# Selection rounds, key norms and output strips in another order, and two low halves subtracted on GpSimd

## The chip, the cores and the metric

The kernel runs on 1 core of a Trainium2 chip. The metric is the device time of one execution in microseconds (us). The profile is of one execution; the times of the runs are given with their median.

## The reference

Two model blocks in a row, each with 512 tokens of width 1024, all in fp32. Only the first matters here. It computes a shift, a scale and a gate from a condition vector, normalizes the input, and projects it with `w_in` to the inputs of two mixers:

```
h = rms_norm(x, norm_g) * (1 + scale) + shift
ssm_u, ssm_z, q, k, v, attn_z, q_idx, k_idx, w_idx = split(h @ w_in)
y_ssm  = s5_mixer(ssm_u, ...) * silu(ssm_z)
y_attn = dsa_mixer(q, k, v, q_idx, k_idx, w_idx, ...) * silu(attn_z)
x = x + gate * (concat(y_ssm, y_attn) @ w_out)
```

`s5_mixer` is a diagonal state space in 32 groups of 16 channels: u goes into 64 complex states per group, a scan runs over time, and the states give y; then `z = gelu(y)` and `z * sigmoid(z @ w_glu + b_glu)`. `dsa_mixer` scores every key for every query with an indexer (`q_idx`, `k_idx`, `w_idx`), keeps the 128 best causal keys of a query, and does softmax attention over those, with RMS-normalized q and k (8 heads of 64) and a bias by distance. The second block (retention, gated linear attention, window attention, feed-forward) is not touched by the change.

## The kernel before

**Products.** A product at fp32 precision is made of three faster ones: each weight tile w is split into `w_hi` (w rounded to the type of TensorE's fast path, a cast on ScalarE, `split_high`, L1211) and `w_lo` (w minus `w_hi`, a subtraction on VectorE, `split_low`, L1852), each activation likewise, and TensorE adds hi by hi, hi by lo and lo by hi. The weights come as a stream of tiles of 1024 rows by 256 columns through SyncE's queue into three raw slots; `w_lo` of a tile takes the place of the raw tile, and `w_hi` has two slots. Split tiles have numbers: 5 and 6 are q, 7 and 8 are k, 9 and 10 are v, 11 and 12 are `w_glu` (of half height), 13 and on `attn_z`. The high part of tile s waits until TensorE is done with tile s - 2; a product waits for the semaphore `w_low`, which counts the low parts. `ahead(gr)` splits the tile after that of group gr.

**Order of the work.** There is no scheduler: each engine has its program written out by hand, in order, and semaphores join them. An instruction that waits holds everything behind it on its engine. The stretch of the change goes from about 158 to 271 us of the span. In it TensorE runs, in this order: the last part of q, the first half of k (tile 7), the states' inputs, the second half, then tile 8, tile 9 and tile 10, each in two halves; between them small products of the state space and of the key norms; then the outputs of the state space (`toep`, `ga_`, `gb_`), their transposes, the GLU product, and the attention, whose first logits open the next stage.

**State space.** `states(half)` on VectorE (L2149 and the multiplications around it) turns the states' inputs, scans them and leaves `ga_`, `gb_`; at the end of the second half `state_ready` is set. `output_strip(q)` on TensorE makes a quarter of the strip of the impulse response in banks 5 and 6, at partitions 0 to 15; `strip_copy(q)` on ScalarE (L1373) takes it to SBUF and counts `strip_act`, two for a quarter; VectorE adds the skip term (L2170, `strip_ready`); GpSimd spreads the strip with eight DMAs into the matrix `toep` (L530). In the output stage each of 16 steps adds `cl_re` by `ga_`, `cl_im` by `gb_` and `toep` by `ut`, for two groups r, both into partitions 0 to 63 of a bank.

**Keys.** ScalarE squares each 128-column piece of k (`sq_ready`); `key_stats(c)` on TensorE sums the squares of a head, for all heads together into an 8 by 512 tile of bank 3; ScalarE takes the root (L1386) and VectorE the reciprocal (L2173); four products with the table `head_rows` (`sgb<-head_rows`) spread it over the partitions, and VectorE multiplies k with it (L2177, `k_ready`). The same for q works otherwise: `query_stats(c)` gives 128 by 32 numbers, one per token and head.

**Selection.** `select_keys(n)` on VectorE does n of 48 rounds, 16 for each of the query tiles 1, 2 and 3: MAX8 finds the eight largest of a row of scores (L2095), MATCH_REPLACE8 marks them as taken (L2096). The rows have 256, 384 and 512 scores in tiles 1, 2 and 3. The rounds are laid into VectorE's program between other work; all that the attention needs of a tile has to be done before its logits.

**After the output stage.** ScalarE copies the outputs, TensorE turns them, ScalarE applies GELU, VectorE makes the low parts (`y_lo`), and TensorE runs the GLU product, in the course of which VectorE does `ahead` for tiles 12 and 13, selection rounds, and the four products with the sigmoid. Then it adds `modv` and sets `mod_ready`, for which TensorE waits before the first logits.

## Time and profile before

| | us |
|---|---|
| median of 3 runs | 1565.63 (1564.47 to 1566.12) |
| the profiled execution | 1562.42 |
| its span in the profile | 1560.4 |
| TensorE busy | 1489.6 (95%) |
| VectorE busy | 857.8 (55%) |
| ScalarE busy | 601.4 (39%) |
| GpSimd busy | 20.7 (1%) |

The span is what the trace shows between the first and the last instruction; the execution's own time has 2.0 us around it. Busy shares are means over the whole program. The line numbers are those of the kernel before. The fp32 products that are not split (those of the state space and the norms) stand in the trace as two records for each instruction.

### The profile page before, as it was taken

Reading aid. Unit: us, or ns where it says so; the run is one execution under the profiler, and the core shown is the slowest. Engines: PE = TensorE matmul, PEld = TensorE weight load, DVE = VectorE, ACT = ScalarE, POOL = GpSimd, SP = SyncE. Lnnn points to the kernel's source line nnn. Section 1 sums busy time; section 2 is a strip of 40 time slices with the busy share of each in tenths; the row PEclk is TensorE's granted clock in tenths of the full one; section 3 lists DMA queues with packets and bytes.
Section 4 is the critical chain, followed back from the end, with each engine's and each line's share of the span. In section 5 each row is a group of like instructions: output and inputs, shape, how many; then the busy total and the mean of one; then the engine's idle time right before and its main releaser. Section 6 shows DMA issues by size and latency. Waiting matters only on the chain.

```text
span 1560.4 us, 19534 instructions
## 1 busy us (share of the span) xinstructions
PE 1489.6 (95%) x7920; PEld 1196.7 (77%) x7920; DVE 857.8 (55%) x1445; ACT 601.4 (39%) x912; POOL 20.7 (1%) x36
## 2 busy tenths in 40 slices
PE   4799998999999999999999999999997999999997
PEld 1575786667887788888888877888886888888886
DVE  5889797785636664333426444433447644444234
ACT  3334515565324654333426434432333322222220
POOL 0011010000000000000000000000000000000000
PEclk8799999999999999999999999999998999999998
DMA  8523254105331211212222212222231232322221
GB/s 320 184 86 80 80 126 149 55 1 189 135 108 57 79 55 55 81 59 81 112 98 91 81 55 81 81 84 105 102 141 70 93 107 83 109 83 100 102 95 55
DMA packets 24472, 152.39 MB, mean 98 GB/s; under 512 B 3472, under 2 KB 6080, under 8 KB 8112
## 3 DMA queue, kind: packets, MB, share of 16 engines
q1 hardware_dynamic: 21872, 137.43, 24.3%
q0 software_dynamic: 2512, 13.72, 3.2%
q8 instruction: 63, 1.03, 0.3%
q14 instruction: 25, 0.20, 0.0%
HBM read 144.55 MB, written 7.88 MB: 98 GB/s over the span
## 4 chain that ended last, share of the span: by engine, by line
PE 86%; DVE 9%; ACT 2%; issue 1%; DMA 1%; SPq 0%; DVEq 0%; ACTq 0%
PE bank L555 84%; DVE score L2115 1%; DMA xr<-xT 1%; PE bank L962 1%; ACT w_hi L1211 1%; DVE score L2096 1%; DVE w_lo L1852 1%; DVE small L2095 1%; PE bank L894 0%; DVE sv L1809 0%; DVE rstd L1883 0%; DVE w_lo L1861 0%; DVE tval L2059 0%; DVE y_lo L1878 0%; DVE rstd L1924 0%
## 5 line engine op out<-in xcount | busy, mean ns | idle before, releaser
L555 PE MATMUL bank<-h_hi,w_hi 128*128 128x512 f32 (+1 forms) x1104 | 441.0, 399 | 12.6 <-DVE h_lo L2618 7.8
L555 PE MATMUL bank<-h_hi,w_lo 128*128 128x512 f32 (+1 forms) x1120 | 438.7, 392 | 0.0
L555 PE MATMUL bank<-h_lo,w_hi 128*128 128x512 f32 (+1 forms) x1104 | 432.2, 391 | 0.0
L1852 DVE TENSOR_TENSOR w_lo<-w_raw,w_hi 128x2048 fp32r<-128x2048 f32 (+2 forms) x106 | 239.2, 2257 | 256.9 <-ACT w_hi L1211 255.4
L555 PEld LDWEIGHTS bank<-h_hi,w_hi 128*128 128x128 f32 (+1 forms) x1104 | 208.1, 188 | 70.5 <-issue 22.2
L1211 ACT CAST w_hi<-w_raw 128x2048 fp32r<-128x2048 f32 (+2 forms) x109 | 204.5, 1876 | 138.7 <-PE bank L555 135.8
L555 PEld LDWEIGHTS bank<-h_hi,w_lo 128*128 128x128 f32 (+1 forms) x1120 | 211.1, 188 | 45.8 <-issue 0.9
L555 PEld LDWEIGHTS bank<-h_lo,w_hi 128*128 128x128 f32 (+1 forms) x1104 | 208.3, 189 | 42.4 <-issue 1.2
L555 PE MATMUL bank<-y_hi,w_hi 128*128 128x512 f32 x272 | 109.8, 404 | 4.6 <-DVE y_lo L1878 4.6
L555 PE MATMUL bank<-y_lo,w_hi 128*128 128x512 f32 x272 | 106.8, 393 | 0.0
L555 PE MATMUL bank<-y_hi,w_lo 128*128 128x512 f32 x272 | 106.8, 393 | 0.0
L555 PE MATMUL bank<-w_hi,h_hi 128*128 128x256 f32 x352 | 102.0, 290 | 0.0
L555 PE MATMUL bank<-w_hi,h_lo 128*128 128x256 f32 x352 | 100.3, 285 | 0.0
L555 PE MATMUL bank<-w_lo,h_hi 128*128 128x256 f32 x352 | 100.2, 285 | 0.0
L1558 ACT ACTIVATE sgb<-bank 128x512 f32<-128x512 f32 x40 | 23.9, 598 | 150.9 <-PE bank L555 150.9
L555 PE MATMUL bank<-f_hi,w_lo 128*128 128x512 f32 (+1 forms) x220 | 76.2, 347 | 0.0
L555 PEld LDWEIGHTS bank<-w_hi,h_hi 128*128 128x128 f32 x352 | 68.2, 194 | 7.3 <-issue 7.3
L555 PE MATMUL bank<-f_hi,w_hi 128*128 128x512 f32 (+1 forms) x196 | 69.7, 356 | 0.0
L555 PE MATMUL bank<-f_lo,w_hi 128*128 128x512 f32 (+1 forms) x196 | 69.4, 354 | 0.0
L555 PEld LDWEIGHTS bank<-w_lo,h_hi 128*128 128x128 f32 x352 | 68.2, 194 | 0.0
L555 PEld LDWEIGHTS bank<-w_hi,h_lo 128*128 128x128 f32 x352 | 68.2, 194 | 0.0
L555 PEld LDWEIGHTS bank<-y_hi,w_hi 128*128 128x128 f32 x272 | 51.6, 190 | 18.9 <-issue 5.7
(382 smaller groups left out, 1826.3 us busy)
## 6 DMA issues: line engine op xcount, KB each, us to landing
w_raw<-wstream SPq DMA_DIRECT2D x120, 1024.0 KB, 4.8
xr<-xT SPq DMA_DIRECT2D x2, 2048.0 KB, 11.1
w_raw<-wstream SPq DMA_DIRECT2D x4, 768.0 KB, 4.1
bias_rows<-bias_table POOLq DMA_DIRECT2D x1, 2560.0 KB, 12.2
bias<-bias_rows POOLq DMA_DIRECT2D x1, 2048.0 KB, 11.9
x_saved<-xr POOLq DMA_DIRECT2D x1, 2048.0 KB, 9.9
xr<-x_saved POOLq DMA_DIRECT2D x1, 2048.0 KB, 8.0
outT<-down SPq DMA_DIRECT2D x16, 128.0 KB, 1.8
```

The lines of the kernel that those rows point to most:

```text
L555: return pe.matmul(out, lhsT, rhs, start=start, stop=stop)
L962: ins = pe.transpose(bank[ST_BANKS[t % 2]][:, j * P:j * P + P], lg[:, n % 2, j, kb * P:kb * P + P], ident)
L1211: act.copy(hi_of(s)[:, 0:kt, :], w_raw[:, i % RAW_SLOTS, 0:kt, :]).then_inc(w_high, 1)
L1558: act.activation(sgb[:, m % 2, :], bank[bk][:, :], func).then_inc(bank_free[bk], 1)
L1852: dve.tensor_tensor(w_low_of(s)[:, 0:kt, :], w_raw[:, i % RAW_SLOTS, 0:kt, :], hi_of(s)[:, 0:kt, :].bitcast(f32), ALU.subtract).then_inc(w ...
L2095: settle(dve.max(m8, s))
L2096: settle(dve.match_replace(s, m8, s, NEG_TAKEN))
L2115: dve.scalar_tensor_tensor(out=score[:, qt, 0:w], in0=sgb[:, i % 2, 0:w], scalar=wi[:, qt, h:h + 1], in1=score[:, qt, 0:w], op0=ALU.mult, ...
```

## The change

- **TensorE, strips.** The four calls of `output_strip` between the halves of tiles 7 to 9 become one call, `output_strips`, before tile 8. Quarter q writes partitions 32q to 32q + 15 of banks 5 and 6, and the 64 products stand in an order in which eight in a row go to different pairs of row and column groups. ScalarE's four `strip_copy` stay where they were.
- **TensorE, outputs.** The two groups r of a step write partitions 0 to 63 and 64 to 127, in place of 0 to 63 both.
- **Key norms.** `key_stats` is done as `query_stats` is, into 128 by 32 numbers; root and reciprocal work on those; `key_rows`, new on TensorE between tile 9 and tile 10, transposes the reciprocals back into 8 by 512, and ScalarE copies them to `rstd` (`kr_row`).
- **VectorE.** The 48 rounds stand at other places; the strip's addition stands before the second `states`; the reciprocal of the keys stands behind it; `split_low` of tiles 10 and 11 is gone.
- **GpSimd.** It subtracts tiles 10 and 11, behind the eight DMAs of `toep` and the memset of `silu_g`.

```diff
@@ -299,6 +299,7 @@
         cl_zero, bias_spread = sem("cl_zero"), sem("bias_spread")
+        kr_turned, kr_row = sem("kr_turned"), sem("kr_row")
         ki_copied, ki_doubled, wi_ready, wi_row, wi_psum, mod_row, gate_row = sem("ki_copied"), sem("ki_doubled"), sem("wi_ready"), sem("wi_row"), sem("wi_psum"), sem("mod_row"), sem("gate_row")
@@ -531,6 +532,18 @@
             pool.memset(silu_g[:, :, :], 0.0).then_inc(silu_zero, 1)
+
+            def split_low(s):
+
+                i = SPLIT_AT[s]
+                kt = STREAM[i][2][2]
+                pool.wait_ge(w_high, s + 1)
+                pool.wait_ge(w_low, s)
+                pool.tensor_tensor(w_low_of(s)[:, 0:kt, :], w_raw[:, i % RAW_SLOTS, 0:kt, :],
+                                   hi_of(s)[:, 0:kt, :].bitcast(f32), ALU.subtract).then_inc(w_low, 1)
+
+            split_low(10)
+            split_low(G["glu"][0].s)
             pool.wait_ge(y_psum, 8)
@@ -762,8 +775,17 @@
                 pe.wait_ge(sq_ready, s0 + c + 1)
-                mm(bank[3][0:HEADS, :], head_cols[:, c, :], sqb[:, (s0 + c) % 2, :], c == 0, c == 3)\
-                    .then_inc(sq_used, 1)
+                for t in range(TT):
+                    ins = mm(bank[3][:, t * HEADS + 2 * c:t * HEADS + 2 * c + 2],
+                             sqb[:, (s0 + c) % 2, t * P:t * P + P], head_ones[:, 0:P:64], True, True)
+                ins.then_inc(sq_used, 1)
+
+            def key_rows():
+
+                pe.wait_ge(rstd_ready, ROOT["k"] + 1)
+                for t in range(TT):
+                    ins = pe.transpose(bank[3][0:HEADS, t * P:t * P + P], stat[:, 0, t * HEADS:(t + 1) * HEADS], ident)
+                ins.then_inc(kr_turned, 1)
@@ -797,35 +819,32 @@
-            def output_strip(q):
-
-                if q:
-                    pe.wait_ge(strip_act, 2 * q)
+            def output_strips():
+
                 for i in range(4):
-                    j = 4 * q + i
-                    for r in range(2):
-                        rows = slice(64 * r, 64 * r + 64)
-                        out = bank[5 + r][0:GCH, i * P:i * P + P]
-                        mm(out, bb_re[rows, j, :], cl_re[rows, j, 0:P], True, False)
-                        ins = mm(out, bb_im[rows, j, :], cl_im[rows, j, 0:P], False, True)
+                    for part in range(2):
+                        bb, cl = ((bb_re, cl_re), (bb_im, cl_im))[part]
+                        for q in range(4):
+                            for r in range(2):
+                                rows = slice(64 * r, 64 * r + 64)
+                                out = bank[5 + r][32 * q:32 * q + GCH, i * P:i * P + P]
+                                ins = mm(out, bb[rows, 4 * q + i, :], cl[rows, 4 * q + i, 0:P], part == 0, part == 1)
                 ins.then_inc(strip_psum, 1)
...
             pe.wait_ge(x_act, 4)
-            output_strip(0)
+            output_strips()
             gr = G["k"][1]
...
             key_stats(1)
-            output_strip(1)
             gemm_half(gr, 1, "fm", h_hi, h_lo)
             key_stats(2)
-            output_strip(2)
             gemm_half(G["v"][0], 0, "tm", h_hi, h_lo)
             key_stats(3)
-            output_strip(3)
             gemm_half(G["v"][0], 1, "tm", h_hi, h_lo)
+            key_rows()
             gemm_half(G["v"][1], 0, "tm", h_hi, h_lo)
-            pe.wait_ge(rstd_ready, ROOT["k"] + 1)
+            pe.wait_ge(kr_row, 1)
             pe.wait_ge(heads_loaded, 16)
@@ -844,7 +863,7 @@
                     j = 4 * q + i
-                    outs = [bank[4 + 2 * (q % 2) + r][0:64, i * P:i * P + P] for r in range(2)]
+                    outs = [bank[4 + 2 * (q % 2) + r][64 * r:64 * r + 64, i * P:i * P + P] for r in range(2)]
                     for g, cl in ((ga_, cl_re), (gb_, cl_im)):
@@ -1368,10 +1387,10 @@
-                act.wait_ge(strip_psum, q + 1)
+                act.wait_ge(strip_psum, 1)
                 for r in range(2):
                     act.copy(strip[:, 8 * q + r:8 * q + 8:2, :],
-                             bank[5 + r][0:GCH, :].rearrange("p (i c) -> p i c", c=P)).then_inc(strip_act, 1)
+                             bank[5 + r][32 * q:32 * q + GCH, :].rearrange("p (i c) -> p i c", c=P)).then_inc(strip_act, 1)
@@ -1383,12 +1402,14 @@
             act.wait_ge(rstd_ready, ROOT["k"])
-            act.activation(root[0:HEADS, :], bank[3][0:HEADS, :], ACT.Sqrt, bias=eps[0:HEADS, 0:1],
+            act.activation(stat[:, 0, :], bank[3][:, 0:32], ACT.Sqrt, bias=eps[:, 0:1],
                            scale=1.0 / 64).then_inc(root_ready, 1)
...
                     evacuate_tm(gr, 1, v32[:, 2:4, 0:WC])
+                    act.wait_ge(kr_turned, 1)
+                    act.copy(rstd[0:HEADS, :], bank[3][0:HEADS, :]).then_inc(kr_row, 1)
                     continue
@@ -1411,7 +1432,7 @@
                              u[:, :, 128 * q:128 * q + 128].rearrange("p t (i c) -> p i t c", c=GCH)[:, 1:8:2, :, :],
-                             bank[4 + 2 * (q % 2) + r][0:64, :].rearrange("p (i t c) -> p i t c", i=4, t=STEPS))\
+                             bank[4 + 2 * (q % 2) + r][64 * r:64 * r + 64, :].rearrange("p (i t c) -> p i t c", i=4, t=STEPS))\
                        .then_inc(y_act, 1)
@@ -2127,6 +2148,7 @@
             stt(qg[:, :], v("q_gain", 0), -0.125, v("k_gain", 0), ALU.mult, ALU.mult)
+            select_keys(6)
             dve.wait_ge(root_ready, ROOT["q"] + 1)
@@ -2155,42 +2177,38 @@
             split_low(8)
-            select_keys(4)
             states(0)
             split_low(9)
-            states(1)
-            settle(dve.memset(ga_[:, :, 0:1], 0.0))
-            dve.memset(gb_[:, :, 0:1], 0.0).then_inc(state_ready, 1)
-            select_keys(8)
-            split_low(10)
             dve.wait_ge(strip_act, 8)
...
             dve.wait_ge(strip_ready, 1)
+            states(1)
+            settle(dve.memset(ga_[:, :, 0:1], 0.0))
+            dve.memset(gb_[:, :, 0:1], 0.0).then_inc(state_ready, 1)
             dve.wait_ge(root_ready, ROOT["k"] + 1)
-            dve.reciprocal(rstd[0:HEADS, :], root[0:HEADS, :]).then_inc(rstd_ready, 1)
-            select_keys(2)
+            dve.reciprocal(stat[:, 0, :], stat[:, 0, :]).then_inc(rstd_ready, 1)
+            select_keys(5)
             for c in range(4):
...
             dve.wait_ge(k_ready, 4)
-            select_keys(14)
-            split_low(G["glu"][0].s)
-            select_keys(9)
+            select_keys(20)
             dve.wait_ge(zt_psum, 4)
...
                 low(AT["z"] + m, y_lo[:, 4 + m, :], y_hi[:, 4 + m, :], z32[:, m, :])
+            dve.wait_ge(w_low, G["glu"][0].s + 1)
             for w, gr in enumerate(G["glu"]):
...
                     if m < 3:
-                        select_keys(1)
+                        select_keys(3)
                     dve.wait_ge(sig_ready, m + 1)
```

How that moves the instructions of VectorE, from the low part of tile 9 on. Before, where the second `states` begins with `tval<-ga_,cos_t` and ends with the two memsets, and the low part of tile 10 is the second w_lo (the selection rounds, the scans and the products inside `states` are not shown):

```order
L1809 TENSOR_TENSOR gb_<-gb_,tval 128x8x63 [waits dve_step]
L1852 TENSOR_TENSOR w_lo<-w_raw,w_hi 128x2048 [waits w_high,dve_step]
L1809 TENSOR_TENSOR tval<-ga_,cos_t 128x512 [waits x_act]
L2162 MEMSET ga_ 128x16 [waits dve_step]
L2163 MEMSET gb_ 128x16 [waits dve_step]
L2095 MAX small<-score 128x8
L1852 TENSOR_TENSOR w_lo<-w_raw,w_hi 128x2048 [waits w_high,dve_step]
L1809 TENSOR_TENSOR tval<-cst,small 16x512 [waits strip_act]
L2170 TENSOR_TENSOR strip<-strip,tval 16x32x16 [waits dve_step]
L2173 RECIPROCAL rstd<-root 8x512 [waits root_ready,strip_ready]
```

And now, with the addition to the strip ahead of the second `states`:

```order
L1830 TENSOR_TENSOR gb_<-gb_,tval 128x8x63 [waits dve_step]
L1873 TENSOR_TENSOR w_lo<-w_raw,w_hi 128x2048 [waits w_high,dve_step]
L1830 TENSOR_TENSOR tval<-cst,small 16x512 [waits strip_act]
L2186 TENSOR_TENSOR strip<-strip,tval 16x32x16 [waits dve_step]
L1830 TENSOR_TENSOR tval<-ga_,cos_t 128x512 [waits x_act,strip_ready]
L2189 MEMSET ga_ 128x16 [waits dve_step]
L2190 MEMSET gb_ 128x16 [waits dve_step]
L2192 RECIPROCAL stat<-stat 128x32 [waits root_ready]
L2116 MAX small<-score 128x8
L2196 SCALAR_TENSOR_TENSOR k<-k,qg,bank 128x512 [waits kr_psum,dve_step]
```

The instruction that waits for `strip_act`, and the addition behind it, have moved ahead of the whole second `states`, of its memsets, and of the reciprocal of the keys; the low part of tile 10 is gone from this queue, and the four products with k stand five rounds behind the reciprocal.

ScalarE's queue in the same stretch, which the change leaves in this order (`k<-bank` is the copy of a piece of k out of its bank, `w_hi` the high part of tiles 9 and 10, the last row the root for the keys; second rows of a pair and the squares are not shown):

```order
L1392 COPY strip<-bank 16x4x128 [waits sq_ready,strip_psum]
L1230 CAST w_hi<-w_raw 128x2048 [waits group_done,raw_loaded2]
L1360 COPY k<-bank 128x512 [waits group_done]
L1392 COPY strip<-bank 16x4x128 [waits sq_ready,strip_psum]
L1360 COPY k<-bank 128x512 [waits group_done]
L1392 COPY strip<-bank 16x4x128 [waits sq_ready,strip_psum]
L1230 CAST w_hi<-w_raw 128x2048 [waits group_done,raw_loaded0]
L1392 COPY strip<-bank 16x4x128 [waits strip_psum]
L1405 ACTIVATE stat<-bank,eps 128x32 [waits rstd_ready,sq_used]
```

The fourth pair of strip copies stands behind the copy of the last piece of k and behind the high part of tile 10, as it did.

GpSimd's queue, from the first and the last DMA of `toep` on:

```order
L531 DMA toep<-strip 16x4096 [waits toep_zero,strip_ready]
L531 DMA toep<-strip 16x32x16
L534 MEMSET silu_g 128x256 [waits state_ready]
L542 ISA
L542 TENSOR_TENSOR w_lo<-w_raw,w_hi 128x2048 [waits w_low,w_high]
L542 TENSOR_TENSOR w_lo<-w_raw,w_hi 128x1024 [waits w_low,w_high]
L548 DMA bias<-bias_rows 128x8x512 [waits y_psum]
```

The two subtractions are new, with an ISA row ahead of them; they stand behind the memset that waits for `state_ready`, and the DMA of the attention's bias stands behind them.

## Rows read from the trace of the kernel before

**Rows 1.** The page: shares of the chain that ended last, by engine.

```profile
PE 86%; DVE 9%; ACT 2%; issue 1%; DMA 1%; SPq 0%; DVEq 0%; ACTq 0%
```

**Rows 2.** Timeline of TensorE: start us, us, engine, line, operation, [idle before <-releaser].

```profile
173.52 1.02 PE L555 MATMUL bank<-sqb,cst 128*8 128x512 f32 x2
...
174.48 0.40 PE L555 MATMUL bank<-cl_re,bb_re 64*16 64x128 f32 x4
...
176.34 0.50 PE L555 MATMUL bank<-h_hi,w_hi 128*128 128x512 f32 x1
...
182.02 1.02 PE L555 MATMUL bank<-sqb,cst 128*8 128x512 f32 x2
...
190.51 1.03 PE L555 MATMUL bank<-sqb,cst 128*8 128x512 f32 x2
...
213.80 3.70 PE L555 MATMUL bank<-rstd,sgb 8*128 8x512 f32 x8
```

**Rows 3.** Timeline of ScalarE, the same columns, 190 to 196 us.

```profile
190.61 0.58 ACT L1341 COPY k<-bank 128x512 f32<-128x512 f32 x1 [4.60 <-PE bank L555]
...
193.45 1.05 ACT L1373 COPY strip<-bank 16x512 f32<-16x512 f32 x2 [1.62 <-PE bank L555]
...
194.41 1.91 ACT L1211 CAST w_hi<-w_raw 128x2048 fp32r<-128x2048 f32 x1
```

**Rows 4.** Timeline of VectorE, the same columns, 163 to 209 us.

```profile
163.89 0.35 DVE L2131 RECIPROCAL stat<-stat 128x32 f32<-128x32 f32 x1 [5.33 <-ACT stat L1357]
...
183.47 2.29 DVE L1852 TENSOR_TENSOR w_lo<-w_raw,w_hi 128x2048 fp32r<-128x2048 f32 x1
...
185.68 0.69 DVE L1809 TENSOR_TENSOR tval<-ga_,cos_t 128x512 f32<-128x512 f32 x1
...
197.57 0.41 DVE L2095 MAX8 small<-score 128x8 f32<-128x256 f32 x1
...
205.42 2.29 DVE L1852 TENSOR_TENSOR w_lo<-w_raw,w_hi 128x2048 fp32r<-128x2048 f32 x1
...
207.63 0.67 DVE L1809 TENSOR_TENSOR tval<-cst,small 16x512 f32<-16x512 f32 x1
```

**Rows 5.** Timeline of GpSimd, the same columns.

```profile
209.30 4.96 POOL L530 DMA_DIRECT2D toep<-strip  x8 [50.68 <-DVE strip L2170]
214.25 0.33 POOL L533 MEMSET silu_g<- 128x256 f32 x1
```

**Rows 6.** Timeline of TensorE: two stages that write several column groups.

```profile
163.93 1.15 PE L555 MATMUL bank<-ut,win_re 128*64 128x64 f32 x32 [0.47 <-ACT stat L1357]
...
224.87 1.93 PE L555 MATMUL bank<-w_raw,silu_g 128*32 128x256 f32 x32
```

**Rows 7.** Timeline of TensorE: the state space's outputs, third part and what follows them.

```profile
227.32 0.65 PE L555 MATMUL bank<-toep,ut 128*64 128x128 f32 x4
...
227.90 0.43 PE L555 MATMUL bank<-cl_re,ga_ 64*64 64x128 f32 x4
...
245.38 1.07 PE L555 MATMUL bank<-w_raw,silu_g 128*32 128x256 f32 x16
```

**Rows 8.** TensorE after its longest idle time: then us, PE busy (x), PEclk, DMA, GB/s.

```profile
1181.75 0.77 PE L555 MATMUL bank<-h_hi,w_hi 128*128 128x512 f32 x1 [7.82 <-DVE h_lo L2618]
...
1181.70:1187.00 5.30, 5.25 (x12) 0.50 0.00 0
```

**Rows 9.** Timeline of VectorE, then of TensorE, 218 to 271 us.

```profile
218.31 0.56 DVE L2095 MAX8 small<-score 128x8 f32<-128x384 f32 x1
...
255.88 1.22 DVE L1852 TENSOR_TENSOR w_lo<-w_raw,w_hi 128x1024 fp32r<-128x1024 f32 x1 [0.33 <-ACT w_hi L1211]
...
257.03 0.69 DVE L2095 MAX8 small<-score 128x8 f32<-128x512 f32 x1
...
253.90 0.77 PE L555 MATMUL bank<-y_hi,w_hi 128*128 128x512 f32 x1 [3.10 <-DVE y_lo L1878]
...
270.56 0.49 PE L555 MATMUL bank<-k,q 64*128 64x128 f32 x4 [2.29 <-DVEq L2201]
```

## The prediction

> **What bounds the kernel now.** I read the chain that ended last, then the timelines of the five engines from 158 to 271 us. The chain is 86% TensorE [rows 1], so what counts is when TensorE gets through a stretch. In this one it runs nearly without a gap: from 163.93 on [rows 6] its first idle time is 3.10 us at 253.90, where the GLU product waits for a low part that VectorE makes behind selection rounds, the second 2.29 us at 270.56, where the first logits wait for VectorE's `modv` [rows 9]. VectorE has slack here: 5.33 us idle before 163.89 [rows 4]. So less work for TensorE pays, as long as no other engine is late. I call t(x) the time in the changed kernel. Up to the strips at 174.48 nothing that TensorE waits for changes, so both agree there.
>
> **TensorE's own savings.** *Strips.* One quarter (with its key sum ahead: 173.52 to 174.48, 0.96 us) takes 174.48 to 176.34, 1.86 us [rows 2]; four take 7.4. Now eight products in a row go to eight different pairs of row and column groups. Such products do overlap: 32 records of 64 columns into two column groups are busy for 1.15 us, of which the last alone is some 0.2, so 30 ns a record; 32 records of 256 columns into four column groups take 1.93 us and 16 take 1.07, 54 ns a record for four times the columns [rows 6, 7]. No row shows records closer than that, so I price the 128 records at 29 ns, 3.7 us. Bounds: 7.4 (no more overlap than now), and 1.9 (eight abreast, against two now, on 7.4). *Outputs.* The four toep records of a step take 227.32 to 227.90, 0.58 us [rows 7]; a whole step is (245.38 - 227.32 - 0.58) / 15 = 1.165, which leaves 0.29 each for the `ga_` and the `gb_` pairs, which already lie in two row groups. With its groups in different columns I give toep 0.31. 16 steps save 4.3 us; bounds 0 and 4.6. *Key sums.* The new form is that of q, which takes within 0.1 us of the 0.96; `key_rows` costs some 0.3. Nothing.
>
> **The new wait.** VectorE now waits for all eight strip copies ahead of the second `states`. TensorE finishes the strips at t = 174.48 + 3.7 = 178.2. Half a tile of k takes 176.34 to 182.02, 5.68 us [rows 2], so tile 8 is done at 178.2 + 5.68 + 0.96 + 5.68 = 190.5, as before. ScalarE's order is unchanged: at 190.6 the copy of the last piece of k (0.58) and its square (0.6), to 191.8; third strip pair to 192.8; high part of tile 10 (1.9) to 194.7; fourth pair (1.05) to 195.7 [rows 3]. The strips have lain in PSUM since 178.2, yet two of ScalarE's copies stand behind TensorE's tile 8. VectorE would come to this wait at 183.5 or a little later: it loses four rounds (0.98 us each: eight take 197.57 to 205.42 [rows 4]) ahead of the first `states`, but the low part of tile 9 waits for ScalarE's high part, which follows the first strip pair. It did so at 183.47 to 185.68 before and does so at 181.3 to 183.6 now. Then it idles for 12 us, until 195.8.
>
> From there: the addition 1.4 (two of 0.67 to 0.68), to 197.2; the second `states` 185.68 to 197.57, 11.9 us [rows 4], to 209.1, `state_ready`; reciprocal 0.35, to 209.5. (The old one, 8 by 512, took over 3 us; that gain is swallowed.) Before, this `states` ran from 185.68 under TensorE's work.
>
> **What it stops.** TensorE: tile 8 done 190.5, key sum 0.96, half of tile 9, key sum, other half. A half takes (213.80 - 190.51 - 2 x 2.82) / 3 = 5.88 us, 2.82 being a key sum and a quarter of strips [rows 2]. It stands at `key_rows` at t = 190.5 + 2 x 0.96 + 2 x 5.88 = 204.2 and waits for the reciprocal: 5.3 us idle. Then it needs the low part of tile 10. GpSimd gets the strip at 197.2, issues its DMAs for 4.96, waits for `state_ready` at 209.1, does the memset (0.33) [rows 5], and only then subtracts.
>
> *The subtraction on GpSimd* is in no row. Below: VectorE's 2.29 us for the same 128 x 2048 [rows 4]. Above: GpSimd's memset writes 256 columns in 0.33; a stream of 2048 at that pace is 2.6 us, two streams (the inputs) 5.3, all three 7.9 [rows 5]. The case lies between VectorE's full price and GpSimd's two streams; I take their middle, 3.8, and keep 2.3 and 7.9. The ISA row ahead of it I take at 0, at most the 1.3 us that a table load would suggest.
> The Trainium skill (GPSIMD Engine Reference, "Engine selection") speaks against this edit: elementwise work with two inputs belongs on VectorE. Its section "Elementwise — side-by-side cycle accounting" gives 4497 ns for 2048 fp32 columns; by that the sum would come out 0.7 us higher. No row here shows it.
>
> So tile 10 starts at 209.4 + 3.8 + 0.1 = 213.3, 9 us after TensorE had finished tile 9. A long gap costs more than itself. After 7.82 us idle, TensorE's granted clock was 0.50, the 1.2 GHz level, for the next 12 products, 5.3 us [rows 8], in place of 12 x 0.237 (24 take 5.68), 2.4 more. I charge 2.4 here. Tile 10's first half ends, and the spreading of the norms starts, at 213.3 + 5.88 + 2.4 = 221.6. Before: 213.80 [rows 2]. **7.8 us late.**
>
> **From there to the logits.** TensorE needs from the spreading to the end of the outputs 245.38 - 213.80 = 31.6 us [rows 2, 7], now 27.3: t = 248.9. VectorE: the products with k are done 4.5 us after the spreading starts (218.31 - 213.80), at 226.1; then 20 rounds: 3 of 0.98, 16 of 1.25 and 1 of 1.5 (MAX8 takes 0.41, 0.56, 0.69 at 256, 384, 512, and MATCH_REPLACE8 grows alike [rows 4, 9]), two clean-ups of 0.4, 25.2 us, to 251.3. That is early enough for the low parts of z, so the 3.10 us before the GLU product go. It buys nothing, since the next bound is VectorE: the point after the low part of tile 12 came 257.03 - 245.38 = 11.65 us after the outputs, and waited for ScalarE [rows 9]; now 260.6. Behind it stand nine rounds in place of three (13.6 us), four products with the sigmoid (2.9), tile 13's low part (2.3), `modv` and hand-over (0.6): 19.4. The logits start at 280.0, before at 270.56 [rows 9]: 9.4 late. The GLU product is done long before, so TensorE has been idle for some 12 us, and pays the 2.4 a second time; before the 2.29 us of idle time there cost no clock. I count +11.9, rounded to **+12 us**. Behind it the work is as before and TensorE-bound, so it comes out at the end: 1562.4 + 12 = 1574.4 for a profiled execution, and on the median, which is 3.2 above that execution, 1565.6 + 12 = **1577.6**.
>
> The moved rounds: six go into VectorE's idle 5.33 us before 163.89 (5.9 us, the reciprocal there 0.6 late, nobody waits for it within that). Tile 11's low part (half size) on GpSimd is due only with the GLU product; its high part comes some 11 us earlier. The DMA of the bias, behind both, waits for the outputs anyway.
>
> **The rivals.**
> 1. *GpSimd much dearer.* The subtraction at 7.9 and the ISA row at 1.3, in place of 3.8: +5.4, 1583.0. Nothing in the trace excludes it; GpSimd did nothing but memsets and DMAs before.
> 2. *No overlap by columns.* Strips at 7.4 (+3.7) and outputs as before (+4.3): +8, 1585.6. The stages in [rows 6] speak against it.
> 3. *Not slower: the strips come in time.* VectorE's wait costs nothing if the fourth strip copy ends by 204.2 - 13.8 = 190.4 (addition, `states`, reciprocal), for GpSimd's sake by 186. Then `states` runs as before, tile 10 starts at 204.3, the spreading at 210.2, the outputs end at 237.5, the logits start at 237.5 + 11.65 + 19.4 = 268.6: 2.0 early, or 0.4 late with one restart of the clock. Time 1563.7 to 1566.0. Against it: ScalarE's queue, where the fourth copy stands behind two pieces of k and a high part.
>    Beyond that, faster needs VectorE's nine rounds to hide as well.
>
> **Numbers.** What a measurement of this kernel can tell from no change is about 0.2%, 3.1 us. Forecast 0.64; rival 1, 0.14; rival 2, 0.12; rival 3, 0.10, of which 0.07 within 0.2% and 0.03 faster. So faster 0.03, same 0.07, slower 0.90. Range: the bounds of the strips (-1.8, +3.7), of GpSimd (-1.5, +5.4) and one clock restart less (-2.4) give 1571.9 to 1586.7; together with some of rival 2, and cutting what is rare above, 1570.5 to 1586.
>
> **What would show it.** VectorE idle for some 12 us before the first row that waits for `strip_act`; TensorE idle for about 9 us before tile 10, released by GpSimd's subtraction, then a dozen products at granted clock 0.50; strips in 3.7 us, a step of outputs in 0.9; no wait before the GLU product, over 10 us before the first logits, released by VectorE. It is wrong if the fourth strip copy comes before 190, if tile 10 starts before 209, or if the logits stand before 274.

## The result, and the profile after

| | before | changed |
|---|---|---|
| median of 5 runs | 1565.69 us (1564.47 to 1568.04) | 1575.83 us (1572.39 to 1578.33) |
| span in the profile | 1560.4 | 1570.2 |
| TensorE busy | 1489.6 | 1482.6 |
| logits, counted from the first `ut` product | 106.63 | 116.14 |

The changed kernel is slower by 0.66%: the ratio is 1.0066, with a 95% interval of 1.0050 to 1.0081, or +10.1 us on the medians. Forecast were 1577.6 us and +12. TensorE has 7.0 us less to do and the program takes 9.8 us more of span. The page says the same in one line (compare [rows 1]): TensorE's share of the chain is down, and GpSimd has entered it.

```profile
span 1570.2 us, 19593 instructions
...
PE 1482.6 (94%) x7948; PEld 1193.3 (76%) x7948; DVE 851.7 (54%) x1443; ACT 602.1 (38%) x913; POOL 27.6 (2%) x38
...
PE 84%; DVE 9%; ACT 2%; issue 2%; DMA 1%; POOL 1%; SPq 0%; DVEq 0%; ACTq 0%; POOLq 0%
```

The start of this stretch moves by up to 5 us from one profiled execution to the next, from causes ahead of it: the first `ut` product starts at 163.93 before [rows 6], at 162.78 in the changed kernel, and between 162.71 and 167.65 in the experiments. So below I count from that product ("at +x"), where executions are compared.

**ScalarE and VectorE.** The timeline of ScalarE in the changed kernel (start us, us, engine, line, operation, [idle before <-releaser]), 187 to 193 us:

```profile
187.28 0.59 ACT L1360 COPY k<-bank 128x512 f32<-128x512 f32 x1 [4.01 <-PE bank L568]
187.89 0.60 ACT L1244 ACTIVATE sqb<-bank 128x512 f32<-128x512 f32 x1
188.60 1.06 ACT L1392 COPY strip<-bank 16x512 f32<-16x512 f32 x2
189.57 1.90 ACT L1230 CAST w_hi<-w_raw 128x2048 fp32r<-128x2048 f32 x1
191.49 1.06 ACT L1392 COPY strip<-bank 16x512 f32<-16x512 f32 x2
```

VectorE in the same kernel, the same columns, 178 to 221 us:

```profile
178.47 2.29 DVE L1873 TENSOR_TENSOR w_lo<-w_raw,w_hi 128x2048 fp32r<-128x2048 f32 x1
192.59 0.68 DVE L1830 TENSOR_TENSOR tval<-cst,small 16x512 f32<-16x512 f32 x1 [11.83 <-ACT strip L1392]
193.30 0.68 DVE L2186 TENSOR_TENSOR strip<-strip,tval 16x512 f32<-16x512 f32 x1
194.02 0.69 DVE L1830 TENSOR_TENSOR tval<-ga_,cos_t 128x512 f32<-128x512 f32 x1
...
205.79 0.07 DVE L2189 MEMSET ga_<- 128x16 f32 x1
205.92 0.33 DVE L2192 RECIPROCAL stat<-stat 128x32 f32<-128x32 f32 x1
...
220.54 1.54 DVE L2196 SCALAR_TENSOR_TENSOR k<-k,qg,bank 128x512 f32<-128x512 f32 x2 [9.54 <-PE bank L568]
```

The last strip pair leaves ScalarE behind a piece of k and a high part, though its data had been in the bank since about 175. VectorE stands still for 11.83 us in front of it, and the second `states`, which ran from 185.68 before [rows 4], runs from 194.02 to 205.79. GpSimd in the same kernel:

```profile
194.28 4.98 POOL L531 DMA_DIRECT2D toep<-strip  x8 [36.81 <-DVE strip L2186]
206.07 0.31 POOL L534 MEMSET silu_g<- 128x256 f32 x1 [6.82 <-DVE gb_ L2190]
206.43 4.50 POOL L542 TENSOR_TENSOR w_lo<-w_raw,w_hi 128x2048 fp32r<-128x2048 f32 x1
...
242.18 2.36 POOL L542 TENSOR_TENSOR w_lo<-w_raw,w_hi 128x1024 fp32r<-128x1024 f32 x1 [31.25 <-ACT w_hi L1230]
```

**TensorE**, timeline of the same kernel: the strips, `key_rows`, the first product of tile 10, the spreading, one step of the outputs and the first record behind all sixteen, the logits.

```profile
173.16 0.44 PE L568 MATMUL bank<-cl_re,bb_re 64*16 64x128 f32 x16
173.38 0.42 PE L568 MATMUL bank<-cl_im,bb_im 64*16 64x128 f32 x16
...
175.09 0.50 PE L568 MATMUL bank<-h_hi,w_hi 128*128 128x512 f32 x1
...
206.31 1.01 PE L787 MATMUL bank<-cst,stat 128*8 128x128 f32 x4 [5.77 <-DVE stat L2192]
211.08 0.55 PE L568 MATMUL bank<-w_hi,h_hi 128*128 128x256 f32 x1 [3.76 <-POOL w_lo L542]
...
219.31 3.70 PE L568 MATMUL bank<-rstd,sgb 8*128 8x512 f32 x8
...
232.23 0.44 PE L568 MATMUL bank<-cl_re,ga_ 64*64 64x128 f32 x4
232.50 0.39 PE L568 MATMUL bank<-cl_im,gb_ 64*64 64x128 f32 x4
232.81 0.44 PE L568 MATMUL bank<-toep,ut 128*64 128x128 f32 x4
...
247.48 1.07 PE L568 MATMUL bank<-w_raw,silu_g 128*32 128x256 f32 x16
...
278.92 0.80 PE L568 MATMUL bank<-k,q 64*128 64x128 f32 x4 [13.03 <-DVEq L2219]
```

Two new waits ahead of tile 10, 5.77 + 3.76 us, and one of 13.03 ahead of the logits, which was 2.29 [rows 9]. The 3.10 us before the GLU product are gone, as forecast, and buy nothing. The windows of the same kernel (us, PE busy (x), PEld, DVE, ACT, POOL, PEclk, DMA, GB/s) show what the granted clock does behind both gaps: 0.50, which is the 1.2 GHz level, then 1.00.

```profile
206.00:212.00 6.00, 1.93 (x8) 1.30 (x9) 4.68 (x17) 0.57 (x1) 4.82 (x2) 0.50 0.86 212
212.00:217.00 5.00, 5.00 (x28) 5.00 (x27) 0.00 (x0) 0.00 (x0) 0.00 (x0) 0.57 0.00 0
217.00:222.00 5.00, 5.00 (x27) 3.39 (x27) 1.42 (x2) 0.79 (x2) 0.00 (x0) 1.00 0.00 0
276.00:284.00 8.00, 5.08 (x14) 4.00 (x15) 4.23 (x15) 2.78 (x5) 0.00 (x0) 0.50 0.00 1
```

Tile 10's first half takes 219.31 - 211.08 = 8.23 us, where I had 5.88 at full clock: 2.35 more. From the logits to the first product of the output projection it is 89.6 us, before 87.3: 2.3 more. The logits are 9.5 us late and that product 11.8; from there to the longest idle time [rows 8] nothing changes (+11.9), and the last stretch took 1.0 us less in this execution. Less the 1.15 us by which this execution reached the first `ut` product sooner, that is the 9.8 us between the two spans.

### The profile page after: what moved, and what is told of

The parts are those of the page before. It is cut to its first block, busy times and chain, and to the rows that moved or that the text cites. A ratio compares the mean times of both kernels' runs of the same rounds, so it can differ in the third digit from the quotient of the medians.

```text
span 1570.2 us, 19593 instructions
## 1 busy us (share of the span) xinstructions
PE 1482.6 (94%) x7948; PEld 1193.3 (76%) x7948; DVE 851.7 (54%) x1443; ACT 602.1 (38%) x913; POOL 27.6 (2%) x38
## 4 chain that ended last, share of the span: by engine, by line
PE 84%; DVE 9%; ACT 2%; issue 2%; DMA 1%; POOL 1%; SPq 0%; DVEq 0%; ACTq 0%; POOLq 0%
PE bank L568 82%; DVE score L2136 1%; PE bank L981 1%; DMA xr<-xT 1%; ACT w_hi L1230 1%; DVE w_lo L1873 1%; DVE score L2117 1%; DVE small L2116 0%; DVE sv L1830 0%; DVE rstd L1904 0%; PE bank L913 0%; DMA w_raw<-wstream 0%; DVE w_lo L1882 0%; DVE tval L2080 0%; POOL toep L531 0%
## 5 line engine op out<-in xcount | busy, mean ns | idle before, releaser
L1873 DVE TENSOR_TENSOR w_lo<-w_raw,w_hi 128x2048 fp32r<-128x2048 f32 (+2 forms) x104 | 235.7, 2266 | 253.8 <-ACT w_hi L1230 252.2
```

The lines of the kernel that those rows point to most:

```text
L1873: dve.tensor_tensor(w_low_of(s)[:, 0:kt, :], w_raw[:, i % RAW_SLOTS, 0:kt, :], hi_of(s)[:, 0:kt, :].bitcast(f32), ALU.subtract).then_inc(w ...
```

## The experiments

The theory is that of the prediction: ScalarE's queue holds VectorE up; that costs two waits and a restart of the clock ahead of tile 10; nine rounds behind it cost a long wait and a second restart at the logits. The main rivals: the subtraction on GpSimd is the cause; the new column groups of the products are.

All ten in one table. The ratio is estimated from all runs of both kernels and can differ from the quotient of the medians by some 0.1%. "Tile 10" and "logits" are TensorE's waits ahead of those two places, in us; the next column counts the logits from the first `ut` product (each in the one profiled execution).

| kernel | median / before | ratio (95%) | tile 10 | logits | logits at |
|---|---|---|---|---|---|
| before | | 1 | 0 | 2.29 | +106.6 |
| the change | 1575.83 / 1565.69 | 1.0066 (1.0050 to 1.0081) | 5.8 + 3.8 | 13.0 | +116.1 |
| e1, states first | 1570.84 / 1565.37 | 1.0038 (1.0025 to 1.0051) | 3.3 | 13.0 | +108.7 |
| e2, tile 10 on VectorE | 1574.48 / 1565.37 | 1.0056 (1.0040 to 1.0072) | 6.9 | 13.0 | +113.0 |
| e3, rounds early | 1566.68 / 1565.37 | 1.0013 (1.0002 to 1.0023) | 5.8 + 3.8 | 3.9 | +107.1 |
| e4, e1 and e3 | 1560.46 / 1565.37 | 0.9965 (0.9953 to 0.9978) | 3.3 | 3.9 | +100.4 |
| e5, columns alone | 1566.24 / 1566.81 | 1.0005 (0.9993 to 1.0017) | 5.2 | 2.3 | +106.5 |
| e6, waits filled | 1573.83 / 1566.81 | 1.0045 (1.0028 to 1.0061) | filled | filled | +115.5 |
| e7, e4 and tile 10 on VectorE | 1556.47 / 1566.81 | 0.9937 (0.9920 to 0.9955) | 0 | 3.9 | +95.9 |
| e8, e7 and tile 11 too | 1554.96 / 1566.81 | 0.9935 (0.9921 to 0.9949) | 0 | 3.9 | +96.0 |
| e9, copies together | 1566.95 / 1565.80 | 1.0000 (0.9987 to 1.0013) | 1.2 | 13.0 | +104.9 |
| e10, rounds in the attention | 1557.88 / 1565.80 | 0.9948 (0.9933 to 0.9963) | 0 | 2.0 | +94.6 |

### e1: the second `states` ahead of the strip's addition

```diff
+            states(1)
+            settle(dve.memset(ga_[:, :, 0:1], 0.0))
+            dve.memset(gb_[:, :, 0:1], 0.0).then_inc(state_ready, 1)
             dve.wait_ge(strip_act, 8)
...
             dve.wait_ge(strip_ready, 1)
-            states(1)
-            settle(dve.memset(ga_[:, :, 0:1], 0.0))
-            dve.memset(gb_[:, :, 0:1], 0.0).then_inc(state_ready, 1)
```

> The changed kernel with one thing undone: the second states and its memsets stand ahead of the wait for strip_act again, all else as changed. Theory (VectorE's place of that wait costs, because ScalarE's fourth strip copy is late): in the changed kernel's trace the low part of tile 9 ends at 180.7, so states ends at 192.6 and the strip's addition at 194.1; key_rows finds its reciprocals (5.8 us of TensorE's idle time go). GpSimd still issues its DMAs first (4.96) and subtracts for 4.5, to 204.0, so some 3 us of waiting for tile 10 stay. The logits start 7.3 to 9.3 us earlier than now: 1566.5 to 1568.5 us, where the changed kernel has 1575.8. Rival (the nine selection rounds in the GLU product are the whole loss): less than 3 us come back, over 1572.8. Rival (GpSimd's subtraction alone): tile 10 still waits 9 us, over 1574.

The ratio falls from 1.0066 to 1.0038. The wait at `key_rows` is gone, the reciprocal is done at 195.5. What is left ahead of tile 10 is GpSimd's own time (timeline of e1, TensorE and then GpSimd):

```profile
204.35 0.36 PE L568 MATMUL bank<-w_hi,h_hi 128*128 128x256 f32 x1 [3.32 <-POOL w_lo L542]
...
271.48 0.80 PE L568 MATMUL bank<-k,q 64*128 64x128 f32 x4 [13.03 <-DVEq L2219]
```

```profile
194.35 4.96 POOL L531 DMA_DIRECT2D toep<-strip  x8 [36.83 <-DVE strip L2189]
199.30 0.33 POOL L534 MEMSET silu_g<- 128x256 f32 x1
199.66 4.55 POOL L542 TENSOR_TENSOR w_lo<-w_raw,w_hi 128x2048 fp32r<-128x2048 f32 x1
```

The logits come 7.5 us sooner than in the change, the median only 5.0, and that lies above what was expected (the lower end of the interval is 1569.3). The step itself, the wait that goes, is shown; the forecast of the time missed. The two profiled executions (1572.39 and 1567.80) are only 4.6 us apart too, so their traces show where the rest went, in places that e1 doesn't touch: 0.3 us between the logits and the output projection, 1.4 us at 480 to 483, and 1.1 us behind the longest idle time. At 480 to 483 e1 ran at granted clock 0.50 (windows of e1, all engines), where the change ran the same instructions at 1.00 (486.4 to 489.8):

```profile
479.30:482.70 3.40, 3.25 (x13) 2.64 (x14) 1.27 (x5) 1.85 (x9) 0.00 (x0) 0.50 0.49 202
```

Both differences belong to the execution and not to the kernel. Of the twelve profiled executions e1, e2, e7 and e9 need 825.4 to 825.5 us from the output projection to the longest idle time and the other eight 823.9 to 824.0; and the last stretch takes 377.7 us in five and 378.7 to 378.9 in seven, before among the seven and the change among the five.

Tile 10 shows such a difference as well. In e1 the wait of 3.32 us costs no clock right behind it: tile 10's first half takes 210.27 - 204.35 = 5.92 us. In e4, with the same instructions and the same wait up to there, it takes 8.34. But from the spreading to the first transpose behind the outputs e1 needs 31.12 us and e4 29.53, so only 0.8 of the 2.4 is left there.

### e2: tile 10's low part on VectorE, ahead of the strip's addition

```diff
# VectorE
             split_low(9)
+            split_low(10)
             dve.wait_ge(strip_act, 8)
# GpSimd
-            split_low(10)
             split_low(G["glu"][0].s)
```

> The changed kernel with the low part of tile 10 back on VectorE, right behind that of tile 9 and ahead of the wait for strip_act, where VectorE idles; tile 11 stays on GpSimd. Theory: TensorE still waits 5.8 us at key_rows, but the 3.8 us of waiting for GpSimd behind it go; the subtraction (2.29 from the end of the high part at 191.5) pushes the strip's addition 1.2 us later. Net 2.5 us earlier: 1573.3 us. If GpSimd's subtraction also hinders VectorE's rounds beside it, more than 4 comes back: below 1572. Rival (GpSimd costs nothing, since the norm reciprocals come last anyway): no earlier than now, 1575.8 or the 1.2 later.

As expected in the trace. The time alone can't tell it from the rival, since the interval reaches up to the change's ratio. The low part takes 2.29 us in the middle of VectorE's idle time, but everything behind it moves by 1.1 us and `key_rows` waits 6.89 in place of 5.77. The 3.76 us for GpSimd are gone, the logits come 3.1 us sooner. Of the change's ten microseconds, GpSimd's share is the smaller.

### e3: six rounds back ahead of the products with k

```diff
-            select_keys(5)
+            select_keys(11)
             for c in range(4):
...
                     if m < 3:
-                        select_keys(3)
+                        select_keys(1)
```

> The changed kernel with six of the nine selection rounds of the GLU stage moved into VectorE's idle 9.5 us ahead of the products with k (11 rounds there, one before each of three sigmoid products). Theory: the six cost 6.8 us where they go, which idle time covers, and free 9.1 us (6 x 1.51) ahead of the logits, whose wait of 13.0 us for VectorE shrinks to 3.9; the restart of TensorE's clock behind a shorter gap may cost less, up to 2.4. 1564.5 to 1566.7 us. Rival (TensorE's delay ahead of the outputs is the whole loss and VectorE would be in time anyway): within 2 us of 1575.8.

At the upper end of what was expected: nearly all that the change loses comes back, with both waits ahead of tile 10 untouched. VectorE's 9.54 us idle ahead of the products with k are 2.58 now, and the wait at the logits is 3.94 in place of 13.03. The nine rounds behind tile 12 were a cost of their own, with free room for them some 50 us earlier.

### e4: e1 and e3 together

The edit is both diffs above.

> The first and the third experiment together: states ahead of the strip wait, and six rounds moved out of the GLU stage; strips, output columns, key norms and GpSimd as changed. Theory: the two losses stand one behind the other on the path, so they add: 7.3 to 9.3, 9.1, and up to 2.4 of clock: 1557 to 1560 us, below the kernel before at 1565.7, because TensorE's savings (5.5 us of strips, 3.4 us of outputs in the changed kernel's trace) then reach the end. Rival (the two are one and the same wait in turn): no better than the better of the two alone, 1565.

0.9965, faster than before by 5 us. The median lies 0.5 above the range that was expected, and far below the rival's 1565. The two losses are independent: by the logits e1 gains 7.5, e3 9.0, both 15.7. The 0.8 that is missing is what e1's execution had kept of tile 10's faster first half (e1, above), which e4's execution ran at the lower clock (204.60 to 212.94).

### e5: the kernel before with only the new column groups

It has `output_strips` in place of the four quarters, and the outputs at `64 * r`, with `strip_copy` and the copies of the outputs reading there. VectorE, the key norms and GpSimd stay as before.

> The kernel before with TensorE's part of the change alone: the 64 strip products in one piece over four column groups, and the outputs' two groups in different columns. Theory: TensorE gets through its own work 8.9 us sooner (strips 5.5, outputs 3.4), but VectorE's queue does not move: its reciprocal for the keys ends at about 212 as before, so TensorE waits some 4 us ahead of the spreading of the norms, and it waits about 7 in place of 3.1 ahead of the GLU product, for low parts that stand behind nine rounds. 1 to 2 us come out at the logits, a longer gap costs some of it: 1563.5 to 1566 us, within 0.2% of before. Rival (TensorE-bound all through the stretch, so the savings come out): 1556.8 us.

No change that can be measured, as expected. TensorE in e5, timeline:

```profile
209.03 0.55 PE L555 MATMUL bank<-w_hi,h_hi 128*128 128x256 f32 x1 [5.24 <-DVE w_lo L1848]
...
255.85 0.77 PE L555 MATMUL bank<-y_hi,w_hi 128*128 128x512 f32 x1 [4.79 <-DVE y_lo L1874]
...
271.63 0.49 PE L555 MATMUL bank<-k,q 64*128 64x128 f32 x4 [2.29 <-DVEq L2197]
```

TensorE saves 8.9 us (5.5 and 3.4, below) and gives back all but 0.1: it waits 5.24 for tile 10's low part, which stands behind eight rounds on VectorE, pays 2.4 for the clock behind that wait (the first half of tile 10 takes 209.03 to 217.32), and waits 4.79 in place of 3.10 before the GLU product. These three add up to 9.3, half a us more than the 8.8 that the logits show (+106.5, before +106.6); that half I did not trace. The time came out as forecast, the first wait in another place: it stands ahead of tile 10, where I had put it ahead of the spreading. So the savings don't hurt, and nothing comes of them without VectorE's new order.

### e6: the waits filled with products whose result nobody reads

```diff
+            keep_busy(22)
             key_rows()
+            keep_busy(13)
...
+            keep_busy(50)
             pe.wait_ge(mod_ready, 5)
```

`keep_busy(n)` is n products of 128 by 512 into bank 7, on top of the change.

> The changed kernel with TensorE kept busy in its three long waits: 22 products of 128 x 512 into an unused bank ahead of key_rows, 13 behind it, 50 ahead of the first logits (each less than the wait it stands in); they compute nothing that is used. Theory (a gap costs the slow clock behind it on top of itself): the spreading of the norms starts some 2.4 us earlier, and the stretch from the first logits to the projection of the output, 89.6 us in the changed kernel and 87.3 in the one before, falls back to 87.3. Together 4 to 5 us: 1571 to 1572 us. Rival (the clock costs nothing beside the waits, because VectorE is late at the logits whatever TensorE does): the first 2.4 are swallowed or not, and no more than 2.4 comes back, 1573.4 or more.

The time is a miss: 1573.83 lies where the rival stood (1573.4 or more). The clock's part is seen at the logits and mostly lost again at tile 10. Three short waits are left, 0.76 us at `key_rows`, 1.27 ahead of tile 10 and 1.71 ahead of the logits. Windows of e6:

```profile
217.00:222.00 5.00, 5.00 (x31) 3.89 (x31) 0.75 (x1) 0.79 (x2) 0.00 (x0) 1.00 0.00 0
222.00:226.00 4.00, 4.00 (x10) 1.80 (x10) 2.61 (x4) 0.00 (x0) 0.00 (x0) 0.56 0.00 0
226.00:230.00 4.00, 4.00 (x23) 4.00 (x23) 3.72 (x13) 0.00 (x0) 0.00 (x0) 0.59 0.00 0
278.00:284.00 6.00, 4.29 (x21) 3.22 (x20) 4.20 (x14) 1.35 (x5) 0.00 (x0) 1.00 0.00 1
```

With the granted clock at 1.00 through tile 10's first half, the spreading starts 2.2 us sooner (+54.3 in place of +56.5). Then the spreading itself, products with 8 rows, ends at a lower clock, and so do the 21 or so behind it: it takes 4.79 in place of 3.70 us, and the pace stays low until 229.3. Of the 2.2 us 0.6 are left at the logits. Whether a faster tile 10 always costs something behind the spreading is not shown: tile 10's first half ran at full clock in e1, e6, e7, e8, e9 and e10, and from the spreading to the first transpose it was 31.1 us in the first four, 29.5 in e9, as in the change, and 28.1 in e10. Right behind the logits the clock stays at 1.00, and the stretch to the output projection takes 87.6 us in place of 89.6: the second restart costs 2.0. In the trace 2.6 us are gained by the output projection; the median is 2.0 below the change's (ratios 1.0045 and 1.0066, their intervals overlap). So both restarts together are a small part of the loss, and less than the 4.8 that I had counted.

### e7: e4 with tile 10's low part on VectorE behind `states`

```diff
             states(1)
             settle(dve.memset(ga_[:, :, 0:1], 0.0))
             dve.memset(gb_[:, :, 0:1], 0.0).then_inc(state_ready, 1)
+            split_low(10)
             dve.wait_ge(strip_act, 8)
```

and GpSimd keeps only tile 11.

> Both orders undone, as in the fourth experiment (1560.5 us), and tile 10's low part on VectorE, right behind states; GpSimd keeps tile 11. Theory: the 3.3 us for which TensorE waits for GpSimd's 4.6 us subtraction ahead of tile 10 go, VectorE pays 2.3 of its 5.8 us idle time ahead of the products with k: 3.3 us better, 1557.2 us. Rival (VectorE is the bound from there on and a subtraction more on it comes out at the end): 1560.5 or worse.

0.9937, as expected. TensorE doesn't wait for over 0.3 us at any place from tile 10 to the end of the GLU product; the logits come at +95.9.

### e8: e7 with nothing left on GpSimd

```diff
# VectorE
-            select_keys(20)
+            select_keys(18)
+            split_low(G["glu"][0].s)
+            select_keys(2)
```

> The seventh with tile 11's low part on VectorE too, two rounds ahead of the low parts of z: GpSimd subtracts nothing. Theory: 1.2 us more on VectorE in a stretch where it waits for ScalarE's high parts of z anyway: within 1.3 us of the seventh. Rival (the offload to GpSimd is what makes the gain): more than 2 us slower than the seventh.

The same as e7, 0.9935: the half tile costs VectorE 1.22 us where it had them to spare. With e7 this is the best version, 10 us faster than before and some 20 faster than the change, and it has none of the GpSimd part.

### e9: the change with ScalarE's four strip copies together

```diff
-            strip_copy(0)
+            for q in range(4):
+                strip_copy(q)
             ahead(G["k"][1])
             head_chunk("k", 2, k32)
-            strip_copy(1)
             head_chunk("k", 3, k32)
-            strip_copy(2)
             ahead(G["v"][0])
-            strip_copy(3)
```

> The changed kernel with one thing moved on ScalarE: its four pairs of strip copies stand one behind the other, right behind TensorE's strips, ahead of the high part of tile 9; VectorE's order, GpSimd and the nine rounds as changed. Theory (VectorE's wait is long only because of ScalarE's queue): the four pairs take 4.2 us from 175.2 of the changed kernel's trace, to 179.4; the high part of tile 9 ends at 181.3, its low part at 183.6, the strip's addition at 185.0 without a wait, states at 196.9. key_rows no longer waits, GpSimd subtracts to about 202 and tile 10 starts then, 9 us sooner than now; VectorE's 13 us ahead of the logits stay. 9 to 11 us better than 1575.8: 1565 to 1567 us. Rival (VectorE's order is at fault by itself, since states now starts late in any case): key_rows waits 3 us or more, and less than 6 us come back.

The loss is gone, with VectorE's order untouched and both subtractions still on GpSimd. ScalarE and VectorE in e9, timelines:

```profile
180.05 4.31 ACT L1392 COPY strip<-bank 16x512 f32<-16x512 f32 x8 [1.53 <-PE bank L568]
184.26 1.90 ACT L1230 CAST w_hi<-w_raw 128x2048 fp32r<-128x2048 f32 x1
186.19 0.59 ACT L1360 COPY k<-bank 128x512 f32<-128x512 f32 x1
```

```profile
186.27 2.29 DVE L1871 TENSOR_TENSOR w_lo<-w_raw,w_hi 128x2048 fp32r<-128x2048 f32 x1 [2.95 <-ACT w_hi L1230]
188.48 0.67 DVE L1828 TENSOR_TENSOR tval<-cst,small 16x512 f32<-16x512 f32 x1
```

The eight copies stand ahead of the high part, VectorE waits 2.95 us for that, and not at all for the strips. So the wait of 11.83 was made by the order of ScalarE's queue, as the prediction had it. The wait at the logits is still 13.04.

### e10: e8 with the three GLU rounds moved into the attention

```diff
-                    if m < 3:
-                        select_keys(1)
...
-SELECT = {2: 1, 3: 1, 6: 1, 7: 1, 8: 1, 10: 1}
+SELECT = {0: 2, 1: 1, 2: 1, 3: 1, 6: 1, 7: 1, 8: 1, 10: 1}
```

> The eighth kernel (1555.0 us) with the last three rounds of the GLU stage moved into the first two steps of the attention, where VectorE idles 5.6 us. Theory: 4.5 us less on VectorE ahead of the logits, where TensorE waits 3.9, so the logits start 3.5 to 4.5 us sooner, and the short gap costs no slow clock (1.3 us): 1549.5 to 1551.5 us. Rival (the rounds only move their delay into the attention, where TensorE waits for VectorE's probabilities): no more than 1.5 us, 1553.5 or more.

A miss; the time came out where the rival stood, 1553.5 or more, and no difference from e8 is shown (0.9948 and 0.9935, their intervals overlap). The logits come 1.4 us sooner than in e8 (wait of 2.0 in place of 3.9), but not by the moved rounds as far as the trace tells: with the same instructions as e8 up to there, this execution was done with the outputs 3.1 us sooner (the clock didn't fall behind the spreading, last section). Then its GLU product ran at granted clock 0.50 from 245.3 to 250.7, where e8's ran at 1.00, and VectorE waited 6.6 us in four pieces for ScalarE (three sigmoids and a high part). And the attention takes longer (91.3 us from the logits to the output projection, 89.0 in e8). TensorE in e10, timeline:

```profile
262.04 0.49 PE L566 MATMUL bank<-k,q 64*128 64x128 f32 x4 [2.01 <-DVEq L2218]
...
274.63 0.67 PE L911 MATMUL bank<-cst,sqb 128*128 128x128 f32 x2 [2.46 <-DVE sqb L2291]
```

The rounds now stand ahead of the scaling of the probabilities, whose transposes TensorE waits for. I had taken VectorE's idle time in the attention for room. But in e8 VectorE idles there for 5.59 us waiting for TensorE, ahead of the place where the rounds now stand; they run once the scores are there, and what waits behind them comes late.

## Why the prediction was right

**The mechanism was right in every step that the traces show.** Step by step, forecast beside trace:

| step | forecast | measured |
|---|---|---|
| strips on TensorE | 3.7 us (1.9 to 7.4) | 173.16 to 175.1: 1.9 to 2.0 |
| VectorE idle for `strip_act` | 12 | 11.83 |
| TensorE idle at `key_rows` | 5.3 | 5.77 |
| subtraction, 128 x 2048, GpSimd | 3.8 (2.3 to 7.9) | 4.50 |
| row ahead of it | 0 (up to 1.3) | 0 (206.38 to 206.43) |
| first restart of the clock | 2.4 | 2.35 |
| spreading late by | 7.8 | 6.7 |
| a step of the outputs | 0.89 | 0.95 |
| outputs to the point behind tile 12 | 11.65 | 11.88 |
| from there to the logits | 19.4 | 19.56 |
| TensorE idle at the logits | some 12 | 13.03 |
| second restart | 2.4 | 2.3 |
| late in sum | 9.4 + 2.4 = 11.9 | 9.5 + 2.3 = 11.8 |

**Sizes that were off, and cancelled.** *Strips*: the step "priced at 29 ns a record" was wrong, and the lower bound, eight abreast, was right: 128 records in (175.1 - 173.16), 15 ns each. TensorE was done with tile 8 sooner by that, and the last strip pair came 2.1 us sooner than in my sum. *GpSimd* took 0.7 more than the middle that I chose. *Outputs*: sixteen steps took 247.48 - 232.23 = 15.25 us, 0.95 each. The toep records start 0.37 us ahead of the next step (232.81 to 233.18), not 0.31; the saving is 16 x (1.165 - 0.953) = 3.4, not 4.3. All this cancels to within 0.1 us at the logits (forecast 280.0 - 163.93 = +116.1, measured +116.1).

The Trainium skill gives 4497 ns for a two-input addition of 2048 fp32 columns on GpSimd (GPSIMD Engine Reference, "Elementwise — side-by-side cycle accounting"). The trace agrees, with 4.50 us for the subtraction, and the half tile's 2.36 us is in line. The advice of the Trainium skill to keep such work on VectorE (GPSIMD Engine Reference, "Engine selection") fits e8, too: it is no slower than e7.

**The forecast against the rivals.** Rival 1 (GpSimd much dearer) falls by the 4.50 us; rival 2 (no overlap by columns) by strips and outputs. Rival 3 (the strips come in time) didn't happen in the change, but e9 made it happen, and its sum holds: it put the logits at 268.6 - 163.9 = +104.7, measured +104.9, and the time at 1566.0 with one restart, measured 1566.95 at a ratio of 1.0000. Tile 10 started 1.0 us sooner than in that sum, but behind a wait of 1.25 us for GpSimd, and the outputs took 0.9 longer; that these cancel is luck.

**The total.** +12 forecast, +10.1 measured; the interval of the ratio makes it 7.8 to 12.7. The traces show +11.8 up to the output projection and 1.0 less in the last stretch. That 1.0 is scatter between executions: e2, which has the same instructions there as the change, took 378.75 us for the last stretch, the change 377.72, before 378.66. The two restarts have their size, 2.35 and 2.3, but the first need not be a loss of that size: in e6, without it, the clock fell sooner behind, and 1.6 of 2.2 us went again. The sum counts both in full, and that it fits to 0.1 us at the logits says nothing about this.

## What to carry to other kernels

When one engine's wait is moved ahead of other work, look at the queue of the engine that serves it, not at when its data are ready: here what stood ahead of a copy of 1.06 us held VectorE up for 11.83, TensorE for 5.77 behind it, and moving the copies brought the time of before back. A saving on the bounding engine is worth nothing until the work behind it on the other engines is brought forward by as much (e5: 8.9 us saved, 0.1 left at the logits); make both edits together, and test them apart. Idle time is room only where the engine's next instruction isn't what the others wait for (e3 gained 9 us in one such place; in e10 the attention took 2.3 us longer). And a difference of 1 to 3 us between two single traces can be the granted clock alone: look at its row before giving it to the edit.

## What was unexpected of the hardware

- **Products in eight different pairs of row and column groups start at four times the rate of those in two.** Sixteen records of 64 rows by 16 columns with 128 columns of moving data start 0.22 us after the sixteen before them, 14 ns a record. With two abreast it was 1.86 us for 32 [rows 2], 58 ns a record: a quarter of the price for four times as many pairs.
- **The granted clock falls behind the products with 8 rows with no gap, in eleven of the twelve profiled executions.** The windows of the kernel before, spreading first, then what follows it:

```profile
213.80:217.40 3.60, 3.60 (x9) 1.40 (x8) 3.12 (x5) 0.79 (x2) 0.78 (x2) 1.00 0.93 100
217.40:221.00 3.60, 3.60 (x19) 3.58 (x19) 3.32 (x9) 0.00 (x0) 0.00 (x0) 0.55 1.00 92
```

  TensorE is busy all the time, and the clock is at 1.2 GHz for most of 3.6 us behind them. In e1, e6, e7 and e8 the drop comes already within them and lasts longer (in e6 until 229.3), for 1.6 us more than in the change. In e10 it doesn't come at all, with the same instructions up to there as e8 (windows of e10, spreading first):

```profile
211.40:215.00 3.60, 3.60 (x10) 1.38 (x9) 3.50 (x7) 0.79 (x2) 0.00 (x0) 1.00 0.95 148
215.00:218.60 3.60, 3.60 (x31) 3.60 (x31) 3.43 (x9) 0.00 (x0) 0.00 (x0) 1.00 0.96 222
```

  So the same code takes 28.1 or 31.1 us from the spreading to the first transpose.
- **A wait of 3 to 4 us sometimes costs clock and sometimes not.** The windows of e1 and of e4 over the first microseconds of tile 10, behind waits of 3.32 and 3.33 us for the same instruction:

```profile
204.30:210.20 5.90, 5.84 (x48) 5.81 (x48) 0.00 (x0) 0.00 (x0) 0.00 (x0) 1.00 1.01 181
```

```profile
204.60:209.00 4.40, 4.40 (x20) 4.40 (x21) 3.56 (x10) 0.00 (x0) 0.00 (x0) 0.50 1.03 123
```

  In this stretch the clock was down behind every wait of 5.2 us and more, and it can be down behind shorter ones: 3.10 us before the GLU product in the kernel before (0.50 from 254.0 to 258.7), even 1.66 there in e10 (0.50 from 245.3 to 250.7), while 1.25 ahead of tile 10 in e9 left it at 1.00. What decides it is open; in one profiled execution a restart can be there or not.
- **GpSimd's subtraction and VectorE's rounds don't disturb each other here.** The subtraction takes 4.50 us beside them in the change and 4.55 in e1, for the most part without them; MAX8 and MATCH_REPLACE8 beside it take 0.43 and 0.41, as they do alone at 223.8. No TENSOR_TENSOR of VectorE ran beside it in these two, so nothing is shown for that.
